# Taps of the depthwise convolution and weight residuals before the FFN: from GpSimd to ScalarE and VectorE

**Trace summary.** How to read it: one execution, slowest core, us unless ns; L and a number is a source line. 1 busy time by engine, 2 the same in 40 slices (tenths; PEclk the granted TensorE clock), 3 DMA queues, 4 the chain that set the end, 5 groups by cost and what they waited for, 6 DMA issues and landing times.

```text
span 302.8 us, 5606 instructions; the slowest of 8 cores (301.5 to 302.8 us)
## 1 busy us (share of the span) xinstructions
PE 283.7 (94%) x2068; PEld 257.3 (85%) x2068; DVE 235.8 (78%) x418; ACT 193.4 (64%) x364; POOL 124.4 (41%) x133
## 2 busy tenths in 40 slices
PE   6798995997989699999999998999999999999996
PEld 6698995775756577767889998999999999999996
DVE  1579899999999996343863979999999998674941
ACT  3676958276487554745882596788878876754700
POOL 0307065488395820000545676556655655200000
PEclk9599999799999799999999999999999999999999
DMA  7999966999898400000859996999999999689510
GB/s 149 297 307 302 272 207 189 275 328 246 148 174 222 177 10 0 3 0 0 262 152 96 266 284 191 288 335 333 294 317 291 295 299 281 205 227 308 181 55 18
DMA packets 22619, 62.73 MB, mean 207 GB/s; under 512 B 4152, under 2 KB 9016, under 8 KB 22464
## 3 DMA queue, kind: packets, MB, share of 16 engines
q1 hardware_dynamic: 22592, 62.38, 74.0%
HBM read 61.13 MB, written 5.44 MB: 220 GB/s over the span
## 4 chain that ended last, share of the span: by engine, by line
PE 59%; DVE 24%; DMA 5%; SPq 5%; issue 4%; ACT 3%; DVEq 0%; ACTq 0%
PE ps L471 30%; PE ps L472 11%; DMA raw<-in_w_stream 5%; DVE cv L1123 4%; PE ps L541 4%; PE ps L542 4%; PE ps L543 4%; DVE ring L1031 3%; SPq L325 2%; DVE cvo L1123 2%; PE ps L615 2%; PE ps L648 2%; PE ps L591 2%; DVE x L1036 1%; SPq L322 1%
## 5 line engine op out<-in xcount | busy, mean ns | idle before, releaser
L1031 DVE TENSOR_TENSOR ring<-raw,ring 128x1024 fp32r<-128x1024 f32 x57 | 74.0, 1301 | 10.6 <-ACT ring L779 10.5
L779 ACT ACTIVATE ring<-raw 128x1024 fp32r<-128x1024 f32 x70 | 72.8, 1051 | 14.0 <-DMA raw<-in_w_stream 14.0
L393 POOL TENSOR_TENSOR ring<-raw,ring 128x1024 fp32r<-128x1024 f32 x13 | 33.5, 2588 | 66.6 <-ACT ring L779 66.6
L471 PE MATMUL ps<-h,ring 128*128 128x272 f32 x240 | 58.0, 338 | 1.0 <-DVE gs L1363 1.0
L472 PE MATMUL ps<-h,ring 128*128 128x136 f32 x240 | 54.1, 225 | 0.0
L471 PEld LDWEIGHTS ps<-h,ring 128*128 128x128 f32 x240 | 45.0, 188 | 1.1 <-DVE gs L1363 1.1
L541 PE MATMUL ps<-ring,x 128*128 128x512 f32 (+1 forms) x96 | 40.5, 422 | 5.8 <-DVE ring L1031 3.3
L472 PEld LDWEIGHTS ps<-h,ring 128*128 128x128 f32 x240 | 45.9, 191 | 0.0
L542 PE MATMUL ps<-ring,x 128*128 128x512 f32 (+1 forms) x96 | 39.2, 409 | 0.0
L543 PE MATMUL ps<-ring,x 128*128 128x512 f32 (+1 forms) x96 | 39.0, 406 | 0.0
L453 POOL TENSOR_TENSOR act<-av,act 128x136 fp32r<-128x136 f32 x22 | 21.8, 992 | 18.0 <-ACT act L1003 18.0
(11 more groups left out here) (186 smaller groups left out, 671.9 us busy)
## 6 DMA issues: line engine op xcount, KB each, us to landing
raw<-in_w_stream SPq DMA_DIRECT2D x94, 512.0 KB, 6.8
out_nk_old<-in_cache_k SPq DMA_DIRECT2D x4, 512.0 KB, 26.7
out_nv_old<-in_cache_v SPq DMA_DIRECT2D x4, 512.0 KB, 29.3
xr<-in_xT SPq DMA_DIRECT2D x4, 418.0 KB, 15.0
ckT<-in_kT_c SPq DMA_DIRECT2D x1, 1536.0 KB, 13.9
cvv<-in_v_c SPq DMA_DIRECT2D x1, 1536.0 KB, 18.7
xr<-in_xT SPq DMA_DIRECT2D x4, 294.0 KB, 7.8
y<-in_xT SPq DMA_DIRECT2D x1, 544.0 KB, 7.1
```

The costliest lines, as they stand in the source:

```text
L393: pool.tensor_tensor(w[:, 1, :], raw[:, n % RAWS, :], w[:, 0, :].bitcast(F32), ALU.subtract).then_inc(w_lop, 1)
L471: pe.matmul(bank(b, N2).rearrange("p (a n) -> p a n", a=2), w_part(n, 0, k), x, start=first, stop=False)
L779: act.activation(cut_piece(n)[:, 0, :], raw[:, n % RAWS, :], ACT.Copy).then_inc(w_hi, 1)
L1031: dve.tensor_tensor(w[:, 1, :], raw[:, n % RAWS, :], w[:, 0, :].bitcast(F32), ALU.subtract).then_inc(w_lod, 1)
```

**Starting point.**

| what | value |
|---|---|
| time, median of 3 | 304.81 us |
| profiled execution: its time, its span on the slowest core | 304.61 us, 302.8 us |
| busy: TensorE, VectorE, ScalarE, GpSimd | 283.7, 235.8, 193.4, 124.4 us |
| TensorE busy in 66 to 75, 85 to 95, 95 to 101 us | 6.98, 9.09, 3.12 us |
| VectorE busy in the same | 8.79, 9.83, 5.96 us |
| GpSimd busy in the same | 7.88, 7.90, 4.13 us |
| TensorE and VectorE busy, 106 to 112 us | 6.00, 5.90 us |
| TensorE and VectorE busy, 112 to 125 us | 13.00, 7.45 us |
| longest TensorE idle in 66 to 122 us | 2.88 us, before 100.90 us, ended by a VectorE residual |
| granted TensorE clock in 95 to 101, 101 to 106, 106 to 112 us | 1.00, 0.66, 1.00 |

**Task.**

```python
h = _rms_norm(x, attn_norm_g)
z = h @ w_in
q, k, v, a, g = split(z)                     # 512 columns each
q = _rms_norm(q per head); k = _rms_norm(k per head)
attn, k_state, v_state = attend(q, k, v)     # dilated windows
u = a * jax.nn.sigmoid(g)
u_ext = jnp.concatenate([conv_left, u], axis=1)
c = _causal_depthwise(u_ext, conv_w, conv_b) # 31 taps per channel, 512 channels
c = jax.nn.silu(_layer_norm(c, conv_ln_g, conv_ln_b))
x = x + jnp.concatenate([attn, c], axis=-1) @ w_out
h = _rms_norm(x, ffn_norm_g)
x = x + (jax.nn.silu(h @ w_gate) * (h @ w_up)) @ w_down
```

**Modification.** GpSimd makes only the first piece's residual and those from piece 22 on; pieces 9, 11, 13, 15, 16 and 19 go to VectorE. VectorE multiplies and adds the 31 taps of chunk 0 alone. For chunks 1 to 3 ScalarE writes each product into a slot of its own, and VectorE sums 16 slots in one reduction, twice per chunk (the second sums 15 products and the first sum).

```diff
-LO_POOL = ([0] + [N_Q + i for i in (1, 3, 5, 7, 8, 11)] + [N_O + i for i in (2, 4, 6, 7, 8, 9, 10, 12, 14, 16)]
+LO_POOL = ([0] + [N_O + i for i in (2, 4, 6, 7, 8, 9, 10, 12, 14, 16)]
            )
-DVE_CT = 2
-
-PRODS = 12
+DVE_CT = 1
+
+FIRST = 16
...
# ScalarE, the product of tap j of chunk c
-                    if i == 0:
-                        act.wait_ge(ag_u, 3 * CT)
-                    if i >= PRODS:
-
-                        c_, j_ = divmod(i - PRODS, TAPS)
-                        if j_ >= 2:
-                            act.wait_ge(cp_a, c_ * (TAPS - 2) + j_ - 1)
+                    if i in (0, FIRST):
+                        act.wait_ge(ag_u, 3 * (CT if i else DVE_CT + 1))
+                    if i >= TAPS and j in (0, FIRST):
+                        act.wait_ge(cp_m if j else cp_a, c - DVE_CT)
+                    slot = prod_b[:, j - FIRST, :] if j >= FIRST else prod_a[:, j, :]
...
# VectorE
+            def add_products(h):
+
+                c, late_ = divmod(h, 2)
+                c += DVE_CT
+                dve.wait_ge(cp_p, (c - DVE_CT) * TAPS + (TAPS if late_ else FIRST))
+                if late_:
+                    dve.wait_ge(cp_a, c - DVE_CT + 1)
+                    dve.tensor_reduce(cv[:, c, TS:NTOK], prod_b[:].rearrange("p j n -> p n j"), AX.X,
+                                      ALU.add).then_inc(cp_m, 1)
+                else:
+                    if c > DVE_CT:
+                        dve.wait_ge(cp_m, c - DVE_CT)
+                    dve.tensor_reduce(prod_b[:, TAPS - FIRST, :], prod_a[:].rearrange("p j n -> p n j"), AX.X,
+                                      ALU.add).then_inc(cp_a, 1)
...
             for t in range(NT):
                 if t == NT - 2:
                     low(18)
+                    low(19)
                 key_meansq(t)
-                taps(4)
+                if t < 4:
+                    taps(4)
+                key_norm(t)
                 if t == 0:
+                    low(16)
                     low(17)
-                if t == 0:
-                    sample_taps()
-                key_norm(t)
-                if t == 1:
-                    query_meansq()
-                    taps(11)
-                elif t in (2, 3):
-                    query_norm(t - 2)
-                    taps(2)
-                elif t == NT - 2:
+                elif t == 1:
+                    query_meansq()
+                    add_products(0)
+                elif t == 2:
+                    query_norm(0)
+                    add_products(1)
+                elif t == 3:
+                    query_norm(1)
+                    sample_taps()
+                    add_products(2)
+                elif t == 4:
                     sample_queries()
+                    add_products(3)
                 else:
-                    taps(5)
+                    add_products(4)
             taps(DVE_CT * TAPS)
+            add_products(5)
```

More of the change, by code:

```diff
@@ L143, in layer @@
         lsq = place("lsq", [P, CT, NTOK], F32, at + 2 * NT * P * 4)
+        prod_a = place("prod_a", [P, FIRST, NQ], F32, at - FIRST * NQ * 4)
         ysq = place("ysq", [P, KT, NTOK], F32, at)
@@ L157, in layer @@
         assert KT * N2 <= 8 * NAG
-        sprod = place("sprod", [P, 2, TS, TAPS], F32, at)
         rroot = place("rroot", [P, NAG])
         rstd = place("rstd", [P, NAG])
-        prod = place("prod", [P, PRODS, NQ], F32, at)
+        prod_b = place("prod_b", [P, FIRST, NQ], F32, at - NAG * 4)
+        assert FIRST * NQ <= 7 * NAG
         tg = place("tg", [P, 2, NAG])
@@ L189, in layer @@
         lr = place("lr", [P, NTOK])
+        sprod = place("sprod", [P, 2, TS, TAPS])
         g1s, g2s, qgs, kgc = small[:, 0:8], small[:, 8:16], small[:, 16:17], small[:, 17:18]
@@ L216, in layer @@
         cv_e, cv_o, cv_s, cv_b, cv_m = (sem(f"conv_{n}") for n in ("own", "other", "samples", "bias", "joined"))
-        cp_p, cp_a, cp_m = (sem(f"conv_{n}") for n in ("products", "products_added", "pool_joined"))
+        cp_p, cp_a, cp_m = (sem(f"conv_{n}") for n in ("products", "first_taps_added", "taps_added"))
         q_g, q_h, q_cp, q_sq, q_ss, q_m, q_rt, q_rc, q_t, q_z, q_b = (sem(f"q_{n}") for n in (
@@ L394, in low @@
                                    ALU.subtract).then_inc(w_lop, 1)
[L396 to L416, removed]
             low(0)
@@ L427, in _ @@
             pool.memset(qb[:], 0.0).then_inc(q_z, 1)
-            low(9)
-            low(11)
             pool.wait_ge(mem_s, 2)
@@ L435, in _ @@
             pool.tensor_tensor(rsx[0:w4, 5:6], ssx[0:w4, 5:6], neg_half[0:w4], ALU.pow).then_inc(x_rc, 1)
[L436 to L439, removed]
             for n in (22, 24, 26, 27, 28, 29, 30, 32, 34, 36):
@@ L852, in prods @@
                     c, j, w, src, dst = tap_args(DVE_CT * TAPS + i)
-                    if i == 0:
-                        act.wait_ge(ag_u, 3 * CT)
-                    if i >= PRODS:
-                        c_, j_ = divmod(i - PRODS, TAPS)
-                        if j_ >= 2:
-                            act.wait_ge(cp_a, c_ * (TAPS - 2) + j_ - 1)
+                    if i in (0, FIRST):
[3 more added lines that the diff above has]
+                    slot = prod_b[:, j - FIRST, :] if j >= FIRST else prod_a[:, j, :]
                     if j == 0:
-                        act.activation(dst, src, ACT.Identity, scale=w, bias=cbs[:, c:c + 1]).then_inc(cp_p, 1)
+                        act.activation(slot, src, ACT.Identity, scale=w, bias=cbs[:, c:c + 1]).then_inc(cp_p, 1)
                     else:
-                        act.activation(dst if j == 1 else prod[:, i % PRODS, :], src, ACT.Copy, scale=w).then_inc(cp_p, 1)
+                        act.activation(slot, src, ACT.Copy, scale=w).then_inc(cp_p, 1)
                     prods_done += 1
@@ L868, in _ @@
             query_squares(0)
+            prods(4)
             high(17)
-            prods(4)
             query_squares(1)
@@ L905, in _ @@
                     high(19)
-                prods(4)
+                prods(5)
                 key_root(t)
@@ L910, in _ @@
                     act.activation(qm[:], qm[:], ACT.Sqrt).then_inc(q_rt, 1)
-                prods(7 if t < 3 else 4)
+                prods(8)
             def exps(m):
@@ L1069, in _ @@
                 x_low(k, 0, OTH, xb_hi, xb_lo)
+            low(9)
             low(10)
+            low(11)
             dve.wait_ge(x_ss, 1)
@@ L1152, in _ @@
             glu_in(1)
+            low(12)
             glu_out(0)
-            low(12)
             glu_in(2)
+            low(13)
+            low(14)
+            low(15)
             glu_out(1)
-            low(14)
             glu_in(3)
```

**After the run.** New time over old: 1.027, so slower.

The changed kernel takes 312.72 us (median of 4 runs) against 304.73 us for the kernel before on the same chip: 1.027 times as long, 95% interval 1.0234 to 1.0305. It is slower by 8.0 us.

The account below looks back on a forecast made before the run. VectorE sets the pace to the sum over chunks; 26 + 2.3 + 3 - 14.3 - 3 - 1 = 13 us later there, plus perhaps 1 us of clock, gave 318 us, 310 to 323 us in 8 of 10 cases.

Parts of the forecast that it names:

- What bounds the stage: VectorE sets the pace from the last GLU product to the sum over chunks; a later sum is a later end.
- The reductions: On VectorE, six sums of 2048 elements across slots, about 2.1 ns per element: 4.3 us each, 26 us added.
- The gain on VectorE: Saved in the stage: 14.3 us for chunk 1's taps, some 3 for chunk 0's undisturbed taps, about 1 for earlier start.
- GpSimd's freed 30 us: The 30 us of work taken off GpSimd were not on the path.
- The waits: The order of ScalarE's 31 further products will make VectorE wait some 3 us in the stage.
- The balance: VectorE's added and saved times together put the sum over chunks 13 us later.
- The two residuals: Two residuals added to VectorE in this stage, at 1.15 us each, 2.3 us together.
- The clock: TensorE idles for the late sum over chunks and comes back at a lower clock, costing perhaps 1 us.
- The other side: Reductions at the adjacent rate, about 2.2 us each, VectorE's balance near zero or below, about 302 us; faster by over 0.5%: 0.08.

**Why the prediction was right, and where it was off.**

**Main cause.** The change is 8.0 us slower because VectorE, which set the pace ahead of the LayerNorm of the convolution, got six reductions that read elements 512 bytes apart, 3.7 us each and 22.4 us together. That is more than it saved by giving up one chunk's taps and by being less disturbed by GpSimd, so its sum over the four chunks started 5.1 us later; TensorE waited for that sum 7.7 us, and the low clock behind the wait cost 2.5 us more. With the same products laid side by side, so that the same reductions read adjacent elements, each took 2.28 us and the kernel 304.43 us, level with 304.05 us for the kernel before on that chip. The stride is not the whole price of the new taps: with the old taps and only the weight residuals moved to VectorE the kernel took 299.47 us, 5.0 us less than with the new taps and adjacent slots.

**What bounds the stage.** It was forecast that VectorE sets the pace from its last GLU product to the sum over the four chunks, that TensorE takes that sum up at once, and that a later sum is a later end. That held: from TensorE's second multiplication by ones, the one for the LayerNorm's variance, to the end the kernels before and after and four variants of them took 185.1 to 185.3 us, whatever had been changed ahead of it.

**The reductions, 26 us forecast: mis-sized.** The step from the reductions across chunks (544 elements in 1.17 us, 1088 in 2.32 us) to 2.1 ns per strided element was right in kind and 15% too high: 2048 elements took 3.73 us on the mean, 1.82 ns each, so the six took 22.4 us. The Trainium skill, page "SBUF — State Buffer", section "Door 1: The DMA port swizzle", tells of 16-byte lines in SBUF, where each access that moves to another line pays. The trace agrees in kind: 1.82 ns per element at 512 bytes apart, 1.11 ns side by side (2.28 us for 2048).

**The gain on VectorE, 14.3 us for the taps of chunk 1, which left VectorE, 3 for the undisturbed taps of chunk 0 and 1 for an earlier start: too small in the last two.** The multiply-adds fell from 28.6 to 10.0 us, so chunk 0 gained 4.3 us beside the 14.3 of chunk 1. The stage began 3.4 us earlier instead of 1: its last GLU product came at 55.65 us instead of 59.08. The prediction had counted GpSimd's freed 30 us as off the path. VectorE waited for none of GpSimd's adds, but they lengthened its multiply-adds (425 and 418 ns with only the residuals moved away from GpSimd, 345 ns with the adds gone too), and GpSimd's residuals held VectorE up. With the six residuals alone moved to VectorE, the kernel took 299.47 us, 4.6 us less than the kernel before; with the taps alone changed it took 318.42 us, 14.4 us more.

**The waits, 3 us forecast: right in size, in part by luck.** VectorE waited 3.3 us for ScalarE's squares and roots in the stage (1.8 and 1.5 us). The forecast put this down to the order of ScalarE's products. That fits the longest wait, 1.63 us for squares: ScalarE had stood 1.61 us until a reduction freed its slots, and made three products before the squares. The next, 0.98 us for a root, came behind a table load of 1.28 us on ScalarE. The kernel before has that load too, and there VectorE had taps and sample products to do meanwhile.

**The balance, 13 us: that is the step that failed in size.** The sum over chunks started 5.1 us later. The reductions gave back 3.6 us of the difference, the earlier start 2.4, the undisturbed multiply-adds 1.3. The rest, under a microsecond, is what small terms of both signs leave: the sample products at 0.67 instead of 0.94 us each, chunk 1's first two products (0.48 and 0.50 us), which the sum had left out, and the overlap of neighbouring multiply-adds, which start 0.26 us apart and are booked at 0.345. The two residuals, put at 1.15 us each where the row quoted shows 1.22, took 2.35 us as a pair.

**The clock, 1 us forecast: too small.** The wait of 7.7 us was followed by a granted clock of 0.61 in 112 to 125 us: matmuls of 512 columns followed one another every 0.43 us at first, at the 1.2 GHz level, and then every 0.23 us, at the 2.4 GHz level. From the first multiplication by ones, for the mean, to the second TensorE needed 8.46 us instead of 5.94. With 30 unread matmuls in the wait the clock stayed at 1.00, that way took 5.92 us and the kernel 310.08 us. So 5.0 us of later sum and 2.5 us of clock make 7.6 of the 7.8 us in the span.

**Where the sum landed.** 318 us was forecast and 312.72 us measured, inside the stated range of 310 to 323 us. The balance was forecast at two and a half times its size and the clock at less than half of its own, so the second miss hid 1.5 us of the first. Direction and mechanism were right; the nearness of the time owes something to that luck.

**The other side.** The strongest way to be wrong was named as reductions at the rate of adjacent elements, 2.2 us each, and a time of 302 us. Made to happen by layout, they took 2.28 us and the kernel 304.43: the wait of TensorE shrank to 4.3 us instead of closing, and the low clock behind it took the 2.8 us by which the first multiplication by ones came earlier than before the change.

**What to carry to other kernels.**

A reduction across slots is better priced with the distance between the elements it reads, here 1.82 against 1.11 ns each: choose the layout for the reader on the bottleneck engine and let the engine with time to spare write apart. Split a change of two halves before judging it: here one half, the residuals, was worth 4.6 us and the other, the taps, cost 14.4 us, and still some 5 us with the better layout. And when a wait of several microseconds opens on TensorE, add to it what the clock costs after it: 2.5 us behind a wait of 7.7, and 2.8 us behind one of 4.3.

**What the runs showed of the hardware.**

GpSimd's subtraction of 128 x 1024 elements took 2.35 to 2.45 us where it started first, and a VectorE instruction with two inputs from SBUF that started behind it ended only with it: an addition of 32 elements took 1.70 us instead of 0.19, GLU products of 158 elements up to 2.46 us instead of 0.32. A reduction, with one input, ran beside it in its usual 0.67 us. The Trainium skill, page "SBUF — State Buffer", section "Who interferes with whom", states both, a VectorE instruction with two SBUF inputs against a GpSimd one that reads SBUF, and no contention for this reduction; the trace agrees, with the numbers above.

ScalarE writing 128 elements of a product 64 bytes apart took 491 ns instead of 389 ns. Over 93 products that is some 9.5 us (an estimate from these two means), no less than the 8.7 us by which VectorE's reductions got shorter; but ScalarE had idle time and VectorE had not, and the kernel gained some 8 us.

TensorE does not need useful work to come back at full clock: 30 matmuls in a 7.7 us wait were worth 2.1 to 3.0 us of the whole kernel, and the clock stayed at 1.00 where it had been 0.61 on the mean.
